# Output projection of a decoder layer: the last tile of 8 rows on four groups of 32 array columns

**Trace summary.** The page is one execution under the profiler, slowest core; times in us unless marked ns, Lnnn a source line. Parts: engine busy times, 40 slices in busy tenths (PEclk is TensorE's granted clock), DMA queues, the critical chain, the costliest instruction groups (busy, mean ns, idle before and its releaser), DMA issues. The chain is left out here.

```text
span 2877.2 us, 41619 instructions
## 1 busy us (share of the span) xinstructions
PE 2508.0 (87%) x16243; PEld 2032.3 (71%) x16243; DVE 1268.6 (44%) x2180; ACT 1035.4 (36%) x1429; POOL 698.0 (24%) x529
## 2 busy tenths in 40 slices
PE   8989699969978996789768999998996978999991
PEld 7966456659958994778747888887444747777770
DVE  1042366645527664544431111011444128888876
ACT  1100276753232324454511111110011236777763
POOL 2231144433224333534301111110003410011102
PEclk9989689989988998999856999999995989999995
DMA  4353800021100003100031111111112039999977
GB/s 135 82 176 95 186 21 1 2 91 44 44 11 1 1 1 147 43 31 23 31 153 48 41 37 43 44 44 57 64 74 90 1 119 367 392 392 384 388 305 264
DMA packets 88472, 321.78 MB, mean 112 GB/s; under 512 B 14893, under 2 KB 36157, under 8 KB 68405
## 3 DMA queue, kind: packets, MB, share of 16 engines
q1 hardware_dynamic: 66982, 266.20, 26.0%
q10 hardware_dynamic: 12752, 28.14, 2.9%
q0 software_dynamic: 8608, 25.65, 2.5%
HBM read 281.40 MB, written 42.74 MB: 113 GB/s over the span
## 5 line engine op out<-in xcount | busy, mean ns | idle before, releaser
L2738 DVE TENSOR_TENSOR ex_low<-ex_raw,ex_high 128x2048 fp32r<-128x2048 f32 x138 | 309.0, 2286 | 27.1 <-ACT ex_high L2734 26.4
L2734 ACT ACTIVATE ex_high<-ex_raw 128x2048 fp32r<-128x2048 f32 x138 | 256.2, 1910 | 23.4 <-ACT o L2928 15.3
L172 PE MATMUL ps<-hx_high,mg_wg 128*128 128x344 f32 x576 | 191.5, 332 | 6.9 <-POOL mg_wg L2260 6.9
L174 PE MATMUL ps<-hx_low,mg_wg 128*128 128x344 f32 x576 | 185.1, 321 | 0.0
L173 PE MATMUL ps<-hx_high,mg_wg 128*128 128x344 f32 x576 | 184.8, 321 | 0.0
L1035 POOL TENSOR_SCALAR np_z<-np_z,np_sm 128x640 f32<-128x640 f32 (+12 forms) x128 | 125.3, 1003 | 231.7 <-DVE np_sm L1001 231.7
L2278 PE MATMUL ps<-o,hx_wb 128*128 128x344 f32 x576 | 170.4, 452 | 0.0
L2260 POOL TENSOR_TENSOR mg_wg<-hx_raw,mg_wg 128x1024 fp32r<-128x1024 f32 x24 | 56.4, 2352 | 429.5 <-ACT mg_wg L2288 429.5
L2749 PE MATMUL ps<-ex_high,ex_xh 128*128 128x512 f32 x368 | 150.4, 409 | 8.3 <-DVE ex_xl L2972 8.3
L2751 PE MATMUL ps<-ex_low,ex_xh 128*128 128x512 f32 x368 | 147.3, 400 | 0.0
L2750 PE MATMUL ps<-ex_high,ex_xl 128*128 128x512 f32 x368 | 147.3, 400 | 0.0
(11 more groups left out here) (566 smaller groups left out, 6103.0 us busy)
## 6 DMA issues: line engine op xcount, KB each, us to landing
ex_raw<-in_w_eg SPq DMA_DIRECT2D x46, 1024.0 KB, 7.3
ex_raw<-in_w_eu SPq DMA_DIRECT2D x46, 1024.0 KB, 9.6
ex_raw<-in_w_ed SPq DMA_DIRECT2D x46, 1024.0 KB, 9.7
hx_raw<-in_w_mg SPq DMA_DIRECT2D x24, 512.0 KB, 4.0
scratch_s_rows<-o ACTq DMA_DIRECT2D x23, 512.0 KB, 9.0
dnp_w<-in_w_dn SPq DMA_DIRECT2D x16, 512.0 KB, 3.5
hg_raw<-in_w_hg SPq DMA_DIRECT2D x16, 512.0 KB, 3.6
ns_pg<-in_cache SPq DMA_DIRECT2D x32, 192.0 KB, 2.8
```

The costliest lines, as they stand in the source:

```text
L172: pe.matmul(out, w[:, 0, k, :], x.high[:, k, tokens], start=first, stop=False)
L174: return pe.matmul(out, w[:, 0, k, :], x.low[:, k, tokens], start=False, stop=final)
L2734: act.activation(self.high[:, q], self.raw[:, q], ACT.Copy).then_inc(self.high_done[q], 1)
L2738: eng.tensor_tensor(self.low[:, q], self.raw[:, q], self.high[:, q], ALU.subtract).then_inc(self.low_done[q], 1)
```

**Old kernel.**

| | before |
|---|---|
| time, median of 3 runs | 2878.43 us (2877.91 to 2883.36) |
| profiled execution, span | 2877.2 us |
| TensorE matmul, busy | 2508.0 us, 87% |
| VectorE, busy | 1268.6 us, 44% |
| ScalarE, busy | 1035.4 us, 36% |
| `mix_out`, first matmul to last | 2006.8 to 2160.3 us |

**Reference program.**

```python
m = (g[:, :, 0] * (o_a @ w_branch[0]) + g[:, :, 1] * (o_b @ w_branch[1])
     + g[:, :, 2] * (o_c @ w_branch[2]))
x = _layer_norm(DEEPNORM_ALPHA * x + m @ w_out, ln1_g, ln1_b)
ffn = _moe(x.reshape(B * L, D), w_router, ...)
...
x = _layer_norm(DEEPNORM_ALPHA * x + ffn + ple_term, ln2_g, ln2_b)
```

**Patch.** Only the tile of 8 rows is touched. Its 1024 output columns become four strips of 256. Strip `a` is written to partitions 32a to 32a+7 of one PSUM bank, by array columns 32a to 32a+31; the loop over the contraction is now outside the loop over the strips. VectorE reads the four strips with four instructions in place of one.

```diff
+QUARTER = D // 4
+
+def quarter(a):
+    return slice(a * QUARTER, (a + 1) * QUARTER)
+
+def strip(a):
+    return slice(32 * a, 32 * a + NB)
...
-                for n in range(2):
+                if t < NBLK:
+                    for n in range(2):
+                        for k in range(KT):
+                            if t == 0 and n == 0:
+                                pe.wait_ge(s[f"w{k}"], 16)
+                            mm = pe.matmul(ps[0:r, 2 * (t % 2) + n, :], mT[:, k, t * BLK:t * BLK + r], w[:, k, n * 512:(n + 1) * 512], start=(k == 0), stop=(k == KT - 1))
+                else:
                     for k in range(KT):
-                        if t == 0 and n == 0:
-                            pe.wait_ge(s[f"w{k}"], 16)
-                        mm = pe.matmul(ps[0:r, 2 * (t % 2) + n, :], mT[:, k, t * BLK:t * BLK + r], w[:, k, n * 512:(n + 1) * 512], start=(k == 0), stop=(k == KT - 1))
+                        for a in range(4):
+                            mm = pe.matmul(ps[strip(a), 2 * (t % 2), 0:QUARTER], mT[:, k, TP:T], w[:, k, quarter(a)], start=(k == 0), stop=(k == KT - 1))
...
-                dve.scalar_tensor_tensor(yy.rearrange("p (n w) -> p n w", n=2), xt[0:r, t % 2].rearrange("p (n w) -> p n w", n=2), ALPHA,
-                                         ps[0:r, 2 * (t % 2):2 * (t % 2) + 2, :], ALU.mult, ALU.add).then_inc(s["read"], 1)
+                if t < NBLK:
+                    dve.scalar_tensor_tensor(yy.rearrange("p (n w) -> p n w", n=2), xt[0:r, t % 2].rearrange("p (n w) -> p n w", n=2), ALPHA,
+                                             ps[0:r, 2 * (t % 2):2 * (t % 2) + 2, :], ALU.mult, ALU.add).then_inc(s["read"], 1)
+                else:
+                    for a in range(4):
+                        o = dve.scalar_tensor_tensor(yy[:, quarter(a)], xt[0:r, t % 2, quarter(a)], ALPHA, ps[strip(a), 2 * (t % 2), 0:QUARTER], ALU.mult, ALU.add)
+                    o.then_inc(s["read"], 1)
```

**Estimate beforehand.** The prediction took TensorE's last-tile matmuls as the bound, with VectorE idle 8.56 us behind them. 2878.4 - 8.6 (idle time) + 0.3 (four reads) + 0.2 (clock) = 2870.3 us, range 2867.5 to 2874.5.

**Effect.** Change in run time: -0.37%.

The changed kernel took 2865.39 us (median of 9 runs, 2861.06 to 2871.25), the kernel before, on the same chip, 2876.08 us (9 runs, 2871.63 to 2883.36). The ratio is 0.9963, 95% interval 0.9951 to 0.9975: 10.7 us less, between 7.2 and 14.1.

The account below looks back on a forecast made before the run.

Parts of the forecast that it names:

- four groups need 16 passes of 0.217 us: Last tile's matmuls on TensorE: four groups side by side take 3.5 us plus something for weight loads, instead of 13.90.
- Its doubt: Last tile's matmuls: groups overlap at least about twofold; twofold alone gives 6.9 us and still saves 7.
- an older stage: Earlier stage spreading matmuls over four groups: 64 passes of 32 columns took 1.08 us, against 1,740 ns in series.
- VectorE's idle time of 8.56 us: VectorE's wait for the last tile's matmuls: time saved there moves the end only by this length; 8.6 us subtracted.
- reading with four instructions in place of one: VectorE's read of the last tile: one 1.21 us instruction becomes four, about 0.1 us each beyond elements; 0.3 us added.
- a slower clock: Scores and transposes after the last tile: emptier TensorE may cost a few tenths through its clock; 0.2 us added.
- nothing was to change behind the stretch: After the barrier: saved matmul time moves the end only by VectorE's idle time; the sum has no term for later stages.
- The starting point: Whole kernel before the change: the sum starts from 2878.4 us.
- The other side: Last tile's matmuls: no overlap, 0.09 us weight loads exposed, 19.6 us replace 13.9, kernel 2884.4; slower by over 0.2%: 0.03.

**Why the prediction was right in its direction and missed in its size.**

**The main cause.** The kernel took 10.7 us less, 2865.39 for 2876.08, and 7.55 us of that are shown to come from the change: the last 8-row tile of the output projection was finished sooner because its matmuls run on four groups of array columns at once: 3.64 us instead of 13.90. With the same 64 passes put on one group alone they took 13.98 us and the kernel 2878.57 us against 2877.50 of before. The stretch from the last tile's first matmul to the next stage shrank from 24.27 to 16.72 us, the same within 0.01 us in two traces of the kernel before and three of the changed one. The other 3.1 us lie behind this stretch, in a part whose code is unchanged; they go with TensorE's granted clock there, and why it differed stays open.

**Side by side or in series.** The prediction held that four groups need 16 passes of 0.217 us, 3.5 us and some weight loading. It was 3.64 us. Its doubt, that the groups might overlap only twofold, came from an older stage with 64 passes of 32 columns in 1.08 us, held against 1.74 us in series at the full clock's 0.85 ns per column. That stage ran at a granted clock of 0.50 (1163.5 to 1164.6 us), where a column takes about twice as long (in the next stage matmuls of 512 columns start 0.43 us apart at 0.50 and 0.23 at 1.00). In series it would have taken some 3.5 us there, as an estimate, and the row already spoke for at least threefold. The Trainium skill, page "TensorE: Matmul & The Clock Gate", Part 3, Measured speedup vs the span model, has 2.38 times for three column groups; the runs here, on four groups, have 13.98 / 3.64 = 3.84 times, and on two 13.90 / 7.04 = 1.97; none has three.

**What bounds it afterwards.** The prediction said that only VectorE's idle time of 8.56 us could be won, since VectorE is busy with the tile before until then. That held: with seven of the eight slices of the contraction left out the matmuls took 0.62 us and the stretch still 16.73 us; with two groups of columns they took 7.04 us and VectorE waited 1.71. The Trainium skill, page "TensorEngine Tiling (Array Packing)", PSUM Bottleneck, says that after a fourfold speedup of TensorE the copying out of PSUM may become the bottleneck. The trace agrees in part: VectorE, which reads PSUM, is the limit and reads without a wait, but what holds it until then is its work for the tile before, and the four reads themselves take 1.69 us.

**What is given back.** The prediction set 0.3 us for reading with four instructions in place of one, and 0.2 for a slower clock. It was 0.48 and 0.49. One read of 256 columns took 0.41 us and followed the last after about 0.43, while one of 1024 took 1.21. And TensorE, with 5.38 us of work in the ten microseconds after, was granted 0.54 of its clock, so that a tile's scores took 3.60 us instead of 2.44. The gain of the stretch was foreseen as 8.1 us and was 7.55.

**What failed: nothing was to change behind the stretch.** The prediction held that time saved in these matmuls moves the end only by VectorE's idle time; everything behind the barrier was to move forward as it was, at no gain or loss, and it had no row for that. That step failed. From its start to the copy of the router's counts the next stage took 64.1 to 64.3 us in both traces of the kernel before, and 60.4 to 61.1 us in the three of the changed one. TensorE, whose matmuls that copy waits for, was granted its full clock, 2.4 GHz, for 10.2 us of that part with the kernel before and for 13.6 to 13.8 with the changed one, and had 1.2 GHz for the rest. The means are 64.17 and 60.68 us, 3.5 apart; with the 7.55 us that makes 11.0, and three comparisons of the medians gave 10.7, 13.7 and 8.4 us (ratios 0.9963, 0.9950 and 0.9966). Only the second of them has an interval that leaves out 7.55 us by itself (0.9933 to 0.9967, or 9.5 to 19.3 us).

That the longer time at the full clock belongs to the change is not shown. With the changed matmuls, but with VectorE delayed so that the stretch took 23.17 us, this part took 63.99 us and the kernel 2875.99 us against 2875.88. But with all passes on one group the stretch was long, 24.35 us, and the part behind it took 60.54 us, and with two groups the stretch was short, 17.70 us, and the part took 64.08, in one trace each. TensorE's unbroken work began at nearly the same point of this part in all of them, 34.0 to 34.8 us in, so the start of this work does not tell them apart either.

**The starting point.** The prediction took 8.1 us from 2878.43, the median of three runs that lay between 2877.91 and 2883.36. In nine runs the median of the kernel before is 2876.08, 2.35 us lower. From there the same sum gives 2868.0, inside the range of 2867.5 to 2874.5; the measured 2865.39 lies 2.1 us under it. Of the 4.9 us between 2870.3 and 2865.39, 2.35 are the starting point and 2.6 the gain, which was 3.1 more behind the stretch and 0.5 less in it. Both errors have the same direction, and neither alone would have left the range: 2878.43 less the measured 10.7 is 2867.7. A range of 7 us was narrow for a kernel whose runs spread over 12 us.

**The other side.** The prediction's way to a slower kernel, 2884.4 us, was passes one after the other with every weight load exposed. It did not occur, and even on one group, with 64 loads of 90 ns in place of 32, the matmuls took only 0.08 us longer than before.

**What to carry to other kernels.**

A small tile of rows at the end of a product costs TensorE as much as a full one as long as it streams the same columns (13.90 us for 32 passes, with 8 rows and with 128): spread its columns over groups of array columns, with the passes alternating between groups, and then look at who reads the result, because the gain ends where that engine's own work ends. Do not go further than needed: here the matmuls could take some 5.3 us before anyone would notice (an estimate: the 7.04 us on two groups less the 1.71 that VectorE then waited). And when a stretch gets shorter, compare the granted clock in the stage behind it with more than one trace of each kernel before taking the rest as merely moved.

**What was not expected of the hardware.**

Passes on different groups overlap over more than the neighbouring pass: with the contraction inside, so that the sixteen passes of a group follow one another, each change of group still saved 0.85 us, about four passes of 0.217 us ((13.98 - 11.42) / 3).

The stage behind the change, whose code is the same, took in its first part either 60.4 to 61.1 us or 63.5 to 64.3 us, with TensorE's clock granted in full for 13.6 to 13.8 us of it or for 10.2, in ten traces without an exception.

TensorE's scores of one tile, 16 passes of 16 columns, took 1.96 us at a granted clock of 1.00, and 3.60 us in a stretch granted at 0.54.
